# Leaving out repeated waits, reordering the waits of each instruction and redrawing the order tables of a streaming encoder on eight cores

### What is the reference?

```python
def ab_layer(h, norm_g, w_in, ...):
    z = rms_norm(h, norm_g) @ w_in
    a_q, a_k, a_v, a_g, b_qkv, b_g, b_beta, b_alpha = split_cols(z, AB_WIDTHS)
    ...
        o_a = swa_prompt(q, k, v, sinks)
    ...
    o_a = o_a.reshape(Bn, T, A_WIDTH) * jax.nn.silu(a_g)
    c, new_hist = causal_conv(b_qkv, conv_hist, conv_w)
    ...
    o_b, s_new = gated_delta_rule(bq, bk, bv, beta, g, s0.astype(f32), chunk)
    o_b = rms_norm(o_b, o_norm).astype(h.dtype).reshape(Bn, T, B_WIDTH) * jax.nn.silu(b_g)
    y = h + jnp.concatenate([o_a, o_b], axis=-1) @ w_out

def pool_layer(h, norm_g, w_in, w_grp, scale, w_out, hist, pos0):
    z = rms_norm(h, norm_g) @ w_in
    u, gate = z[..., :C_WIDTH], z[..., C_WIDTH:]
    ...
    pooled = jnp.concatenate(means, axis=-1) - u.astype(f32)
    mixed = jnp.einsum('btgc,gcd->btgd', pooled.reshape(Bn, T, POOL_GROUPS, C_GROUP), w_grp.astype(f32))
    mixed = (mixed.reshape(Bn, T, C_WIDTH) * scale.astype(f32)).astype(h.dtype)
    y = h + (mixed * jax.nn.silu(gate)) @ w_out
```

### Which lines change?

A small class sits between each engine's program and its waits. It keeps, for its engine, the highest value that was waited for on each semaphore, and leaves out a wait that this value already covers. Within a piece the waits are put in another order, the bank's first and the wait for the data last. All five order tables and all bank numbers are new; the set of pieces and what each computes are the same.

```diff
+class Waits:
+    def __init__(self, e):
+        self.e = e
+        self.met = {}
+
+    def wait_ge(self, s, v):
+        if self.met.get(s.name, 0) < v:
+            self.met[s.name] = v
+            self.e.wait_ge(s, v)
...
         def tensor_program(e):
+            on = Waits(e)
             free = {}
 
             def take(b):
                 if b in free:
-                    s, v = free[b]
-                    e.wait_ge(s, v)
+                    on.wait_ge(*free[b])
...
             def PC(u, c, j):
                 b, = home["PC", u, c, j]
-                e.wait_ge(dve_xT0, tiles(u)[-1] + 1)
+                on.wait_ge(dve_xT0, tiles(u)[-1] + 1)
...
+                take(b)
                 if u == 1:
-                    e.wait_ge(pool_set, 3)
+                    on.wait_ge(pool_set, 3)
                 else:
-                    e.wait_ge(pool_ha, u - 1)
-                take(b)
+                    on.wait_ge(pool_ha, u - 1)
...
             def LX(u, m):
                 a, b = home["LX", u, m]; fin = m == levels(u)[-1]
-                e.wait_ge(dve_R, n_lev(u, m))
                 if m == 2:
-                    e.wait_ge(pool_Xt1, 1 + 2 * u)
+                    on.wait_ge(pool_Xt1, 1 + 2 * u)
                 else:
-                    e.wait_ge(act_Xt, n_xt(u, m // 2))
+                    on.wait_ge(act_Xt, n_xt(u, m // 2))
+                on.wait_ge(dve_R, n_lev(u, m))
...
             def EM(q, n):
                 b, = home["EM", q, n]; NT = size(put(q))
-                e.wait_ge(act_p1, 2 * q + n + 1)
+                take(b)
                 if q == 0:
-                    e.wait_ge(ld_w1["m"], 32)
-                take(b)
+                    on.wait_ge(ld_w1["m"], 32)
+                on.wait_ge(act_p1, 2 * q + n + 1)
```

The heads of the tables of PE and POOL (LD.0 to LD.2 load three quarters of the first convolution weights, LD.3 and LD.4 those of c1 and c2, LD.5 the weights of q, LD.6 those of kv; LD.9 and LD.10 are the gates):

```diff
 ORDER_PE = """
-NB.0:0 NB.1:1 PQ.0:2 PK.0:3 PQ.1:4 PK.1:5 NB.2:6 PC.0.0.0:7 PC.1.0.0:0 PC.1.0.1:1 PQ.2:6 PK.2:7 PC.1.0.2:2 PC.1.0.3:3 PC.0.1.0:4
+NB.0:0 PC.0.0.0:1 NB.1:2 PQ.0:3 PQ.1:4 NB.2:5 PK.0:6 PK.1:7 PC.1.0.0:0 PC.1.0.1:1 PQ.2:2 PK.2:5 PC.1.0.2:3 PC.1.0.3:6 PC.0.1.0:4
...
 ORDER_POOL = """
-LD.7 LD.5 LD.6 LD.2 LD.0 LD.1 LD.3 NA.0 NA.1 NA.2 LD.8 LD.9 HO.0.0 PK.0 PK.1 HO.0.1 LD.4 LD.10 HA.2 PK.2 LD.11 NA.3 MZ DY3.0
+LD.7 LD.1 LD.0 LD.2 LD.5 LD.6 LD.3 LD.8 NA.0 NA.1 LD.9 LD.4 LD.10 HO.0.0 NA.2 PK.0 PK.1 HA.2 HO.0.1 PK.2 MZ NA.3 HO.0.2 DY2.0
```

More of the change, by code:

```diff
@@ new lines @@
+PC.2.2.0:6 AV.2.0:2 PC.2.2.1:7 AS.2.1.0:5 AS.2.1.1:0 PC.2.2.2:2 G.1.1:5 SW:30 DG.1.0:4 DV.1:3 AC.1:0 SK.0:6 G.2.1:7 AS.3.0.0:4
+NB.5:1 NB.6:6 SK.1:3 DG.1.1:4 PC.2.2.3:3 AS.3.0.1:0 AS.3.1.0:4 PQ.5:1 AV.2.1:0 DK.1.0:64 DK.1.1:23 AS.3.1.1:6 PK.5:4 SO:2 L1.1:6
+AT.4:3 AV.3.0:0 LR.1.2:2 LX.1.2:63 SK.2:2 LR.1.4:0 PQ.6:6 LX.1.4:32 PK.6:0 LR.1.8:1 SK.3:3 PC.3.0.0:4 PC.3.0.1:2 PC.3.0.2:3
+LX.1.8:15 PC.3.0.3:7 LR.1.16:1 AC.2:5 PC.3.1.0:4 LX.1.16:21 AS.4.0.0:2 LR.1.32:1 PC.3.1.1:3 PC.3.1.2:7 LX.1.32:21 G.3.0:5
@@ new lines @@
+PC.3.1.3:2 PC.3.2.0:1 AV.3.1:4 LC1.1:3 G.4.0:6 LC2.1:0 DT.2.0:4 PC.3.2.1:3 DW.1.0:0 DW.1.1:7 DT.2.1:2 AS.4.0.1:5 SA.1.0:40
+AS.4.1.0:7 AS.4.1.1:5 NB.7:1 AT.5:3 AV.4.0:2 G.3.1:7 AV.4.1:5 SB.1.0:04 G.4.1:2 PC.3.2.2:0 PC.3.2.3:4 DY2.2:5 DG.2.0:3 AS.5.0.0:1
+SA.1.1:61 NB.8:6 AS.5.0.1:5 DG.2.1:0 AS.5.1.0:4 PC.4.0.0:5 SB.1.1:61 AS.5.1.1:3 AT.6:4 DK.2.0:06 PC.4.0.1:1 AC.3:3 DK.2.1:06
+AV.5.0:4 PQ.7:0 AV.5.1:6 AS.6.0.0:4 AC.4:3 AS.6.0.1:6 PC.4.0.2:7 PC.4.0.3:2 OC.0.0:4 AS.6.1.0:6 L1.2:5 DV.2:1 PK.7:4 LR.2.2:3
@@ new lines @@
+PC.4.1.0:6 LX.2.2:51 AS.6.1.1:3 LR.2.4:5 G.5.0:1 LX.2.4:35 PC.4.1.1:7 LR.2.8:2 AT.7:3 G.6.0:0 PC.4.1.2:5 LX.2.8:42 AV.6.0:3
+PC.4.1.3:6 PC.4.2.0:4 PC.4.2.1:7 LR.2.16:2 PQ.8:3 PC.4.2.2:5 PC.4.2.3:6 LX.2.16:21 NB.9:0 LR.2.32:2 G.5.1:1 G.6.1:2 NB.10:4
+LX.2.32:75 PK.8:6 AS.7.0.0:7 AS.7.0.1:0 OC.1.0:5 LC1.2:4 PC.5.0.0:7 PC.5.0.1:0 AC.5:1 LC2.2:4 G.7.0:2 DW.2.0:4 DW.2.1:5 DT.3.0:1
+AS.7.1.0:7 PC.5.0.2:4 PC.5.0.3:0 AV.6.1:3 DT.3.1:1 PC.5.1.0:6 AV.7.0:5 AS.7.1.1:3 PC.5.1.1:1 PQ.9:7 PK.9:4 O.0.0:3 SA.2.0:05
@@ new lines @@
+AC.6:6 PC.5.1.2:1 G.8.0:0 AT.8:5 DY2.3:2 SB.2.0:67 DG.3.0:4 AS.8.0.0:5 AS.8.0.1:2 PC.5.1.3:6 PQ.10:7 DG.3.1:3 AS.8.1.0:5
+AS.8.1.1:2 SA.2.1:41 DV.3:6 AV.7.1:3 AT.9:5 DK.3.0:12 DK.3.1:34 G.7.1:1 AV.8.0:2 L1.3:3 SB.2.1:54 AS.9.0.0:6 LR.3.2:3 AS.9.0.1:2
+G.8.1:6 LX.3.2:35 AS.9.1.0:2 AV.8.1:4 PC.5.2.0:3 LR.3.4:5 PC.5.2.1:0 PC.5.2.2:2 LX.3.4:41 PC.5.2.3:5 LR.3.8:4 NB.11:1 NB.12:3
+LX.3.8:04 LR.3.16:1 PK.10:0 G.9.0:4 LX.3.16:25 AS.9.1.1:1 AV.9.0:3 LR.3.32:2 AC.7:5 LX.3.32:61 PC.6.0.0:2 PC.6.0.1:3 AC.8:6
@@ new lines @@
+AV.9.1:7 LC1.3:0 AT.10:1 PC.6.0.2:5 PC.6.0.3:6 PC.6.1.0:7 DT.4.0:0 LC2.3:1 DW.3.0:4 DW.3.1:1 PC.6.1.1:2 PQ.11:3 PK.11:0 PC.6.1.2:5
+AS.10.0.0:6 NB.13:4 AS.10.0.1:1 PC.6.1.3:6 DT.4.1:1 AS.10.1.0:7 AS.10.1.1:2 AV.10.0:1 G.10.0:3 G.9.1:7 G.10.1:0 PC.6.2.0:2 NB.14:1
+AT.11:5 PC.6.2.1:6 PC.6.2.2:3 PC.6.2.3:7 AS.11.0.0:5 DY2.4:4 AS.11.0.1:1 DG.4.0:5 AS.11.1.0:4 AS.11.1.1:1 PQ.12:0 PQ.13:4 AC.9:2
+DG.4.1:6 PK.12:3 DK.4.0:72 AV.10.1:5 G.11.0:6 DK.4.1:15 PC.7.0.0:7 PC.7.0.1:2 AT.12:0 PK.13:3 AC.10:1 PC.7.0.2:5 L1.4:0
@@ new lines @@
+AS.12.0.0:7 AV.11.0:2 PC.7.0.3:1 LR.4.2:0 LX.4.2:27 AS.12.0.1:0 PC.7.1.0:2 PC.7.1.1:7 LR.4.4:0 PQ.14:5 LX.4.4:10 PC.7.1.2:4
+PC.7.1.3:3 AS.12.1.0:1 LR.4.8:0 PK.14:2 AV.11.1:7 LX.4.8:10 AS.12.1.1:6 PC.7.2.0:1 LR.4.16:7 PC.7.2.1:0 G.12.0:6 LX.4.16:74
+G.11.1:3 PC.7.2.2:7 PC.7.2.3:4 DV.4:1 AT.13:0 O.0.1:5 NB.15:2 G.12.1:1 NB.16:6 O.1.0:0 AS.13.0.0:7 AS.13.0.1:4 PC.8.0.0:2 OC.1.1:6
+AC.11:7 AV.12.0:5 PC.8.0.1:3 AS.13.1.0:6 AS.13.1.1:4 PQ.15:5 AV.12.1:6 PC.8.0.2:7 PK.15:0 PC.8.0.3:1 SA.3.0:46 AV.13.0:2 G.13.0:3
@@ new lines @@
+PQ.16:4 SB.3.0:71 O.1.1:6 AC.12:2 PC.8.1.0:7 PC.8.1.1:1 OC.2.0:3 G.14.0:5 AT.14:0 G.13.1:2 PC.8.1.2:3 PC.8.1.3:7 AV.13.1:0
+AS.14.0.0:1 SA.3.1:52 AS.14.0.1:6 PC.8.2.0:1 PC.8.2.1:0 PK.16:5 AS.14.1.0:6 O.2.0:2 AS.14.1.1:3 G.14.1:7 OC.2.1:6 AT.15:2 O.2.1:3
+LR.4.32:1 AS.15.0.0:0 SB.3.1:42 PC.8.2.2:5 PC.8.2.3:1 LX.4.32:04 AV.14.0:2 G.15.0:7 LC1.4:6 G.16.0:0 AC.13:3 AS.15.0.1:4 DT.5.0:2
+LC2.4:6 AS.15.1.0:5 AV.14.1:1 AS.15.1.1:4 AT.16:6 G.15.1:3 DW.4.0:5 AV.15.0:4 DW.4.1:1 O.3.0:7 AV.15.1:6 DT.5.1:2 AS.16.0.0:4
@@ new lines @@
+AS.16.0.1:5 O.3.1:1 AC.14:6 AS.16.1.0:7 AV.16.0:2 AS.16.1.1:4 OC.3.0:5 SA.4.0:67 G.16.1:0 SB.4.0:27 DY2.5:6 O.4.0:5 AV.16.1:4
+DG.5.0:6 O.4.1:2 DG.5.1:7 DK.5.0:46 DK.5.1:13 SA.4.1:57 O.5.0:4 AC.15:6 L1.5:1 SB.4.1:35 LR.5.2:7 O.5.1:1 LX.5.2:27 AC.16:3 E2.0:5
+LR.5.4:2 DV.5:0 OC.3.1:6 E2.1:7 LX.5.4:32 EU.0.0:5 EU.0.1:3 LR.5.8:7 EU.1.0:2 LX.5.8:65 EG.0.0:3 LR.5.16:7 EG.0.1:6 EP.0.0:5
+E2.2:7 EP.0.1:2 LX.5.16:41 EP.1.0:3 EU.1.1:5 LR.5.32:7 EM.0.0:4 EM.0.1:1 OC.4.0:0 O.6.0:2 LX.5.32:65 DT.6.0:7 DT.6.1:4 LC1.5:0
@@ new lines @@
+EO.0.0:6 LC2.5:1 EO.0.1:5 DW.5.0:0 DW.5.1:6 EU.2.0:1 EU.2.1:7 EG.1.0:5 EP.1.1:4 EG.1.1:1 O.6.1:2 O.7.0:7 DY2.6:0 O.7.1:3 SA.5.0:20
+EG.2.0:6 DG.6.0:7 EP.2.0:4 OC.4.1:5 EM.1.0:2 EM.1.1:1 EG.2.1:0 E2.3:6 SB.5.0:37 DG.6.1:4 DK.6.0:21 EO.1.0:5 SA.5.1:37 DK.6.1:46
+EO.1.1:2 EP.2.1:1 L1.6:4 EU.3.0:6 O.8.0:7 LR.6.2:5 EG.3.0:1 LX.6.2:43 EM.2.0:2 EM.2.1:5 SB.5.1:70 O.8.1:4 EO.2.0:3 LR.6.4:2
+EG.3.1:6 LX.6.4:57 EO.2.1:0 OC.5.0:3 LR.6.8:2 EU.3.1:5 E2.4:7 LX.6.8:30 O.9.0:2 LR.6.16:5 EU.4.0:3 LX.6.16:70 EP.3.0:5 DV.6:1
@@ new lines @@
+EG.4.0:7 LR.6.32:0 EP.3.1:1 EU.4.1:5 LX.6.32:01 EM.3.0:4 EM.3.1:6 O.9.1:0 LC1.6:7 E2.5:1 EG.4.1:4 LC2.6:2 OC.5.1:7 DT.7.0:6
+EU.5.0:3 DT.7.1:5 DW.6.0:1 DW.6.1:2 EO.3.0:0 EO.3.1:7 EG.5.0:6 EU.5.1:5 EP.4.0:0 DY2.7:7 O.10.0:1 SA.6.0:23 DG.7.0:5 O.10.1:7
+DG.7.1:3 SB.6.0:45 EP.4.1:0 EM.4.0:1 E2.6:2 DK.7.0:64 EG.5.1:0 SA.6.1:52 EU.6.0:1 EM.4.1:3 EG.6.0:5 DK.7.1:72 SB.6.1:16 EO.4.0:4
+L1.7:3 EO.4.1:7 LR.7.2:2 EP.5.0:1 OC.6.0:6 DV.7:0 LX.7.2:32 EP.5.1:1 EM.5.0:6 LR.7.4:4 O.11.0:3 EM.5.1:2 EG.6.1:7 LX.7.4:15
@@ new lines @@
+EO.5.0:4 LR.7.8:6 EU.6.1:2 EO.5.1:0 LX.7.8:15 E2.7:6 O.11.1:4 EP.6.0:2 LR.7.16:0 EU.7.0:3 LX.7.16:16 EG.7.0:5 LR.7.32:0 OC.6.1:1
+EG.7.1:6 EP.6.1:1 O.12.0:0 O.12.1:7 LX.7.32:42 E2.8:1 EM.6.0:5 EU.7.1:4 LC1.7:1 DT.8.0:2 DT.8.1:3 EM.6.1:6 LC2.7:4 EU.8.0:5
+DW.7.0:1 EP.7.0:4 DW.7.1:6 EO.6.0:0 EO.6.1:2 SA.7.0:31 EP.7.1:6 EU.8.1:0 EP.8.0:2 EG.8.0:1 EP.8.1:5 EM.7.0:7 EM.7.1:0 DY2.8:4
+EG.8.1:3 DG.8.0:6 SB.7.0:70 EO.7.0:2 E2.9:4 EO.7.1:5 SA.7.1:67 EM.8.0:0 EM.8.1:2 DG.8.1:4 EU.9.0:6 EU.9.1:5 DK.8.0:10 DK.8.1:32
@@ new lines @@
+EO.8.0:4 EO.8.1:1 OC.7.0:0 EG.9.0:3 L1.8:2 SB.7.1:76 E2.10:5 EG.9.1:0 EP.9.0:4 O.13.0:1 LR.8.2:7 EU.10.0:6 LX.8.2:24 OC.7.1:5
+O.13.1:1 LR.8.4:7 EU.10.1:6 LX.8.4:25 O.14.0:4 LR.8.8:7 DV.8:2 E2.11:5 EP.9.1:6 EG.10.0:7 LX.8.8:31 O.14.1:2 EM.9.0:3 LR.8.16:5
+EM.9.1:1 EG.10.1:0 LX.8.16:63 EP.10.0:5 EP.10.1:1 LR.8.32:4 EO.9.0:6 EO.9.1:3 EU.11.0:2 LX.8.32:57 EM.10.0:1 EM.10.1:6 LC1.8:3
+EU.11.1:4 LC2.8:5 EG.11.0:7 EO.10.0:1 DW.8.0:3 EO.10.1:0 SA.8.0:52 E2.12:6 EG.11.1:1 SB.8.0:30 DW.8.1:5 EP.11.0:6 EU.12.0:2
@@ new lines @@
+EG.12.0:3 SA.8.1:50 EU.12.1:4 EP.11.1:2 OC.8.0:6 EG.12.1:5 SB.8.1:26 EM.11.0:7 EM.11.1:1 EP.12.0:0 O.15.0:4 O.15.1:2 EP.12.1:6
+EO.11.0:7 EM.12.0:1 E2.13:3 EO.11.1:4 OC.8.1:2 EU.13.0:0 EU.13.1:6 O.16.0:3 EM.12.1:1 O.16.1:7 EP.13.0:4 EO.12.0:0 EP.13.1:2
```

(79 more changed lines are left out.)

901 lines of the change are left out of this document (391 added, 510 removed).

### What did one profiled run look like?

The page is one execution under the profiler, slowest core; times in us unless marked ns, Lnnn a source line. Parts: engine busy times, 40 slices in busy tenths (PEclk is TensorE's granted clock), DMA queues, the critical chain, the costliest instruction groups (busy, mean ns, idle before and its releaser), DMA issues.

```text
span 795.4 us, 25799 instructions; the slowest of 8 cores (785.9 to 795.4 us)
## 1 busy us (share of the span) xinstructions
PE 698.0 (88%) x8611; PEld 496.8 (62%) x8611; DVE 566.3 (71%) x1336; ACT 484.3 (61%) x983; POOL 227.7 (29%) x290
## 2 busy tenths in 40 slices
...
DMA packets 40260, 87.82 MB, mean 110 GB/s; under 512 B 7551, under 2 KB 12927, under 8 KB 38470
## 3 DMA queue, kind: packets, MB, share of 16 engines
...
## 4 chain that ended last, share of the span: by engine, by line
PE 59%; DMA 12%; issue 10%; DVE 10%; ACT 6%; POOL 1%; SPq 1%; DVEq 0%; ACTq 0%; POOLq 0%
PE psb L618 16%; PE psb L613 11%; PE psb L643 8%; PE psb L966 5%; DMA hd<-t_hx 4%; DMA t_Wab<-wab 3%; DVE t_EA L1350 2%; DMA t_EA<-hd 2%; PE psb L815 2%; PE psb L1031 2%; PE psb L830 1%; DMA yp<-t_EA 1%; DVE t_EA L1358 1%; PE psb L700 1%; PE psb L835 1%
## 5 line engine op out<-in xcount | busy, mean ns | idle before, releaser
L643 PE MATMUL psb<-t_EA,t_Wab 128*128 128x259 bf16 x768 | 104.8, 288 | 8.3 <-DVE t_EA L1350 3.4
L1350 DVE SCALAR_TENSOR_TENSOR t_EA<-psb,t_par,t_EA 128x256 f32<-128x256 f32 x216 | 93.7, 473 | 5.2 <-ACT t_EA L1101 5.0
L643 PEld LDWEIGHTS psb<-t_EA,t_Wab 128*128 128x128 bf16 x768 | 75.5, 103 | 29.5 <-issue 13.6
L618 PE MATMUL psb<-t_Wab,t_EA 128*128 128x512 bf16 (+3 forms) x408 | 84.2, 353 | 7.8 <-DMA t_Wab<-wab 5.3
L613 PE MATMUL psb<-t_EA,t_Wab 128*128 128x128 bf16 (+1 forms) x1088 | 69.2, 224 | 5.8 <-issue 2.3
L613 PEld LDWEIGHTS psb<-t_EA,t_Wab 128*128 128x128 bf16 x1088 | 65.3, 101 | 9.3 <-issue 8.2
L618 PE MATMUL psb<-t_Wab,t_xb 128*128 128x512 bf16 (+1 forms) x272 | 65.9, 387 | 1.2 <-DVE t_DT L1604 1.2
L613 PE MATMUL psb<-t_xb,t_Wab 128*128 128x128 bf16 (+1 forms) x1088 | 64.2, 218 | 1.1 <-DVE t_DT L1604 1.1
L618 PEld LDWEIGHTS psb<-t_Wab,t_EA 128*128 128x128 bf16 (+1 forms) x408 | 39.0, 101 | 41.4 <-issue 13.2
L613 PEld LDWEIGHTS psb<-t_xb,t_Wab 128*128 128x128 bf16 x1088 | 60.3, 98 | 3.0 <-issue 1.5
L1149 ACT ACTIVATE t_EA<-psb,t_negM 128x512 bf16<-128x512 f32 (+2 forms) x72 | 45.7, 656 | 25.4 <-PE psb L701 19.8
...
## 6 DMA issues: line engine op xcount, KB each, us to landing
...
```

What stands on the lines that cost most here:

```text
L618: i = e.matmul(bank[b][0:NT, 0:n], lhsT=xT[:, k, 0:NT], rhs=W[:, k, 0:n], start=(k == 0), stop=(k == 7))
L643: i = e.matmul(bank[b][:, 0:259], lhsT=WC(c)[:, j, k, :], rhs=XT[u % 2][:, k, :], start=(k == 0), stop=(k == 7))
L1350: e.scalar_tensor_tensor(out=yv[k % 4], in0=bank[bk][:, r:r + 256], scalar=w, in1=yv[k % 4], op0=ALU.mult, op1=ALU.add).then_inc(dve_tap)
```

### What were the times without the change?

| what | value |
|---|---|
| median of 3 executions | 797.66 us (796.8 to 799.89) |
| profiled execution, its own time | 797.07 us |
| span of its slowest core (4) | 795.4 us (all cores 785.9 to 795.4) |
| PE (TensorE matmul) busy | 698.0 us, 88% |
| PEld (weight load) busy | 496.8 us, 62% |
| DVE (VectorE) busy | 566.3 us, 71% |
| ACT (ScalarE) busy | 484.3 us, 61% |
| POOL (GpSimd) busy | 227.7 us, 29% |
| chain that ended last | PE 59%, DMA 12%, issue 10%, DVE 10%, ACT 6% |

### Faster or slower?

The edit saved 0.86% of the run time.

The changed kernel takes 790.87 us (median of 13 executions, 786.62 to 794.77) against 797.66 us for the kernel before in the same rounds. The ratio is 0.9914, 95% interval 0.989 to 0.9939: 6.9 us faster. In some executions one half of the chip ran at a lower granted clock and the kernel took 4 to 9% longer: ratios and intervals leave these out and medians do not, so gains of a few us are taken from the ratio. The profiled execution has a span of 791.5 us on its slowest core, which is core 4 as before.

The account below looks back on a forecast made before the run. It took TensorE to bound the middle but not the head, where the DMA engines are full up to 60 us. Savings of 3, 4 and 1 us made 8 us off 797.66 us: 790 us, range 777 to 803 us.

Parts of the forecast that it names:

- The total: Whole kernel: 8 us off 797.66 us, to 790 us; chance 0.60 for faster by over 0.5%.
- Repeated waits: Waits across the kernel: leaving out repeated ones was to save 60 exposed waits at 0.07 us, 4 us.
- its queue hides such waits: Where TensorE is nearly always busy: its queue hides the other repeated waits, so leaving them out saves nothing there.
- The new order within a piece: Waits within a piece: putting the last-arriving wait last was to save 0.07 us where it applies, 1 us more.
- The earlier first convolution: Head: its weights ahead of those of q and kv, 3 us of TensorE's 21.5 us idle (20 to 100 us) back.
- the tables otherwise 0: Middle of the kernel: the new tables' effect, unreadable from the old trace, put at 0 with a spread of 10 us.
- the whole load that the prediction read as its start: Head: a weight load ends 26.19 us after it began, and only then does the first convolution start.
- The way to the other side: Between 100 and 500 us: new tables lower TensorE's share by 3 in 100, 12 us more, ending at 802 us.

### Why was the prediction right in its time and wrong in its terms?

The main cause of the measured gain, 797.66 to 790.87 us, is the leaving out of waits that an earlier wait of the same engine had already covered, above all on TensorE. With nothing but that done, on all engines, the kernel was 8.5 us faster (ratio 0.9894, 0.9861 to 0.9928); done on TensorE alone it was 6.9 us faster (ratio 0.9914). Issuing the same waits five times in place of once cost 107.1 us on TensorE alone.

- **The total.** I predicted 790 us and 790.87 us was measured. That the two are so close is luck: the waits gave more than forecast and the tables took where they were to give, and the two misses met in the sum.
- **Repeated waits, 4 us predicted.** The mechanism was right: each is an instruction of its own, and most of its time is hidden (on TensorE 9 ns of 106 reach the run time). The size was less than half of what was measured, 8.5 us. I had assumed 60 exposed waits at 0.07 us, a count that I took from no row; at that price 8.5 us would be 121 of the 1,371. The price came from one row of issue. The prediction also said that where TensorE is nearly always busy its queue hides such waits. On core 4 it was busy for 99.87 us of the stretch from 500 to 600 us; with TensorE's repeated waits issued five times no stretch of 100 us had more than 92.72 us. So where TensorE is nearly always busy the single waits fit beside its work, and the multiplied ones do not.
- **The new order within a piece, 1 us predicted.** All the changes of the waits together gave 0.9878 and the repeats alone 0.9894, with overlapping intervals. The sign fits (1.3 us by the ratios); the size is neither shown nor refuted.
- **The earlier first convolution, 3 us predicted, and the tables otherwise 0.** This step failed. The new tables alone made the kernel slower, ratio 1.0037 (1.0013 to 1.0061), about 3 us. The prediction wanted 3 us of TensorE's 21.5 us of idle time between 20 and 100 us back; with the tables alone that idle time was 22.6 us on core 4, and 22.4 us with the whole change. The early start reached the sample's convolution (12.8 us earlier on core 4) and the first solve level (4.4 us), but the prompt's convolution started 2.8 us later. Nor had the sample's waited for the whole load that the prediction read as its start: it began at 29.3 us, and that load ended at 33.50 us. The lead was given back: 0.6 us was left at the last convolution, and the output projection ended 2.3 us later. An early start pays only as far as the last piece that depends on it moves.
- **The way to the other side**, a lower share of TensorE between 100 and 500 us from the new tables, did happen, at about a third of the 12 us that I gave it: 357.52 us busy in these 400 us fell to 353.28 us with the tables alone on core 4 (83.59 + 88.22 + 92.73 + 92.98 against 80.81 + 89.54 + 91.46 + 91.47). Over the eight cores the mean fall is 2.1 us. It starts between 100 and 200 us, where every core did fewer matmuls (981 to 1,000 in place of 1,027 to 1,037) at a lower granted clock (0.86 to 0.90 in place of 0.93 to 0.95). Whether late pieces or the lower clock came first is not shown.

The new waits with the old tables took 0.9878 of the time before, and with the new tables 0.9914. The difference, 0.0036, is as large as the loss that the tables show by themselves, 0.0037, so nothing speaks against the two parts of the change simply adding. The two ratios come from different rounds and their intervals overlap; the direct evidence is the run of the tables alone. Which of the many moved pieces makes that loss was not tried and stays open.

The Trainium skill, Perfetto Trace Analysis, Identifying Dependency Chains, says that an instruction which waits on several engines may have separate semaphore instructions put ahead of it for the further conditions. This case agrees: 1,371 waits left out made the page's instruction total smaller by 1,371, and 3,072 put in on TensorE made it larger by 3,072 (25,799 to 28,871), with 8,611 matmuls in each.

The Trainium skill, Perfetto Trace Analysis, Tensor Engine Instruction (MATMUL, LD_WEIGHTS), says that the profiled window of a matmul begins when it starts to prefetch its data, after decoding and after its waits. The traces agree as far as they can, since the profile models where a matmul ends: a convolution matmul has a median of 275 ns with its repeated waits absent, single and fivefold, while the whole run goes from 791.95 to 905.06 us.
